# Three attention stages worked in pairs of heads instead of groups of four, with a new order around the key selection

## The edit

The three kinds of heads go through the pair scheme of the latent heads, in helpers that they now share (`head_max`, `head_exp`, `head_probs`, `head_turn`, `head_weigh`, `head_output`).

- A block of query weights is 128 columns of all eight row chunks, one pair: 4, 4 and 8 blocks instead of 6, 6 and 12.
- Masks are products on TensorE in fp32r: identity times causal mask, times window, and, for the selected heads, times the mask that the selection writes. VectorE takes the maximum from PSUM.
- A forgetting head's sums enter by a product over 16 rows: the gate makes each head's logits twice, in rows 0 to 7 and 8 to 15; keys hold (sums, 1), and a copy for each head holds (-1 at its row, its sums). The turn by TensorE and its copy go. The forget weights, twice, are loaded by POOL after the latent projection.
- In the even layer the sliding keys and values are made in pair 2, their rotation in pair 3, and the sliding queries are rotated pair by pair. The first half of the output projection stands ahead of the last pair's values.
- In the odd layer the index queries and the index key are copied, rotated and roped between the projections; the index heads' scores alternate with the first four pairs of queries; keys follow after head 5; the other four pairs of queries are made while VectorE selects keys, and VectorE ropes them between rounds of the selection. All sixteen heads' queries are kept in SBUF (`QT`). Then the eight pairs run without queries.

The core of the diff:

```diff
-Q_PARTS = ((0, 3), (3, 6), (6, 8))
-            def q_groups(name, w, n, at):
-                for g in range(n):
-                    for part, (k0, k1) in enumerate(Q_PARTS):
-                        load(STREAM[name] + 3 * g + part, cols(w, g, at=at)[:, k0:k1, :])
+            def q_pairs(name, w, n, at):
+                for p in range(n):
+                    load(STREAM[name] + p, cols(w, p, P, at))
...
+            pool.wait_ge(w_used, STREAM["wo"] + 8)
+            forget = a["e_w_in_2"][0].rearrange("(k p) n -> p k n", p=P)[:, :, 1536:1536 + FOXH]
+            for j in range(2):
+                pool.dma_start(FG[:, :, j, :], forget).then_inc(in_forget, 16)
...
# VectorE, even layer
+            chain.link(nc.vector.tensor_tensor_scan(CUM[:, :], const("ones")[both, 0:1].broadcast_to([2 * FOXH, S]), LX[:, :],
+                                                    0.0, ALU.mult, ALU.add))
+            nc.vector.tensor_scalar(KS[:, :], CUM[:, :], forget[both, 0:1], forget[both, 1:2], ALU.mult, ALU.add)
+            for h in range(FOXH):
+                nc.vector.tensor_scalar(QS[:, h, :], CUM[:, :], forget[both, 2 + h:3 + h],
+                                        forget[both, 2 + FOXH + h:3 + FOXH + h], ALU.mult, ALU.add).then_inc(fg_vec, 1)
+            for p in range(PAIRS):
...
+                    query_prep(even_block(p + 2))
...
+                for hh in range(2):
+                    head_max(EVEN + 2 * p + hh, SINK[:, 1, 2 * p - 8 + hh:2 * p - 7 + hh] if p >= 4 else None)
...
+                for hh in range(2):
+                    head_probs(EVEN + 2 * p + hh, p >= 4)
...
+                if 4 <= p + 1 < PAIRS:
+                    even_rope(p + 1)
+                if p:
+                    for hh in range(2):
+                        head_output(EVEN + 2 * p - 2 + hh, p - 1, half_of(hh))
...
# VectorE, selection and selected pairs
-            for _ in range(TOPK // 8):
+            for r in range(TOPK // 8):
                 for k0, k1 in Q_TILES:
                     chain.link(nc.vector.max(M8[:, :], W[:, k0:k1]))
                     chain.link(nc.vector.match_replace(W[:, k0:k1], M8[:, :], W[:, k0:k1], TAKEN))
+                if r + 3 < PAIRS:
+                    odd_rope(r + 3)
+                if r + 6 < PAIRS:
+                    query_prep(STREAM["dsq"] + r + 6)
+            nc.vector.tensor_tensor(KEEP, SEL[:, :], const("causal"), ALU.add).then_inc(ox_vec, 1)
+            prep(b)
+            prep(b + 1)
+            for p in range(PAIRS):
+                for hh in range(2):
+                    head_max(ODD + 2 * p + hh)
+                for hh in range(2):
+                    head_probs(ODD + 2 * p + hh)
+                if p:
+                    for hh in range(2):
+                        head_output(ODD + 2 * p - 2 + hh, p - 1, half_of(hh))
...
# TensorE
+            def even_scores(p):
...
+                for hh in range(2):
+                    h = EVEN + 2 * p + hh
+                    pe.wait_ge(at_exp, h - 1)
...
+                        nc.tensor.matmul(bank[:, k0:k1], q[:, at], key[:, 0:n], start=True, stop=False, skip_group_check=True)
+                        if p < 4:
+                            nc.tensor.matmul(bank[:, k0:k1], QS[:, 2 * p + hh, at], KS[:, 0:n], start=False, stop=False,
+                                             skip_group_check=True)
+                            mm = nc.tensor.matmul(bank[:, k1 - P:k1], EYE, AFTER, start=False, stop=True, skip_group_check=True)
+                        else:
+                            mm = nc.tensor.matmul(bank[:, k0:k1], EYE, KEEP[:, k0:k1], start=False, stop=True,
+                                                  skip_group_check=True)
+                    mm.then_inc(at_score, 1)
...
+            def odd_queries(p):
+                c = STREAM["dsq"] + p
+                ready(c)
+                hold(pe, at_qr, odd_rotated(p - 2) if p >= 2 else 0)
...
+            for h in range(IH):
+                hold(pe, ix_act, h - 1)
...
+                if h % 2:
...
+                    odd_queries(h // 2)
+                    if h > 1:
+                        odd_rotate(h // 2 - 1)
...
+            for p in range(4, PAIRS):
+                odd_queries(p)
+                odd_rotate(p - 1)
+            odd_rotate(PAIRS - 1)
...
+            for p in range(PAIRS):
+                for hh in range(2):
+                    odd_scores(p, hh)
+                    if p:
+                        head_turn(ODD + 2 * p - 2 + hh)
+                if p:
+                    odd_weigh(p - 1, 0)
+                    odd_weigh(p - 1, 1)
...
+            pe.wait_ge(at_exp, last + 2)
+            odd_down(0)
+            head_turn(last)
+            head_turn(last + 1)
+            odd_down(1)
+            odd_weigh(PAIRS - 1, 0)
+            odd_weigh(PAIRS - 1, 1)
+            gate_row(2, MOD[:, 64:72])
```

More of the change, by code:

```diff
@@ L36 @@
 FOXH = 8
-N_SMALL = 7
+N_SMALL = 6
 ROUND = 1.5 * 2.0 ** 23
@@ L318, in two_blocks_kernel @@
             CKL = sb("ckv_low", [P, S], F32R, into=stage)
+            FG = sb("forget_weights", [P, DC, 2, FOXH], into=stage)
         with ExitStack() as stage:
@@ new lines, in head_probs @@
+            def head_probs(h, sink=False):
+                r = h % GH
+                dve.wait_ge(at_exp, h + 1)
+                if sink:
+                    chain.link(nc.vector.tensor_tensor(SM[:, r, 2:4], SM[:, r, 2:4], SM[:, r, 4:6], ALU.add))
+                chain.link(nc.vector.reciprocal(SM[:, r, 6:8], SM[:, r, 2:4]))
+                for t, (k0, k1) in enumerate(Q_TILES):
+                    ins = nc.vector.tensor_scalar(PR[r][:, k0:k1], PR[r][:, k0:k1], SM[:, r, 6 + t:7 + t], None, ALU.mult)
+                ins.then_inc(at_prob, 1)
@@ L1507, in _, with query_prep @@
             prep(STREAM["fv"] + 1)
+            def query_prep(c):
+                prep(c, whole(DC * P))
+            query_prep(even_block(0))
             dve.wait_ge(fg_mm, 1)
-            for g in range(2):
-                ins = nc.vector.tensor_scalar(LX[:, g, :], MB[0:4, g * S:(g + 1) * S], FB4[:, g:g + 1], None, ALU.add)
-            ins.then_inc(fg_vec, 1)
+            forget, both = const("forget"), slice(0, 2 * FOXH)
+            dve.wait_ge(in_small, 16 * N_SMALL)
+            nc.vector.tensor_scalar(LX[:, :], ACC[both, 1024:1024 + S], FB16[:, 0:1], None, ALU.add).then_inc(fg_vec, 1)
@@ L1588, in _ @@
+            prep(b + 2)
+            for hh in range(2):
+                head_output(EVEN + 2 * PAIRS - 2 + hh, PAIRS - 1, half_of(hh))
             b = STREAM["ewo"]
@@ L1642, in _ @@
-            ins.then_inc(key_vec, 1)
-            query_parts("dsq", 0)
+            for j in range(2):
+                dve.wait_ge(ox_act, j + 1)
+                half = slice(2 * j, 2 * j + 2)
+                chain.link(nc.vector.tensor_tensor(IQ[:, half, :], T[:, half, :], wide(COSP[:, :], 2), ALU.mult))
+                dve.wait_ge(ox_mm, j + 1)
+                chain.link(nc.vector.tensor_tensor(T[:, half, :], two(scores_of(j)), wide(SINP[:, :], 2), ALU.mult))
+                nc.vector.tensor_tensor(IQ[:, half, :], IQ[:, half, :], T[:, half, :], ALU.add).then_inc(ox_vec, 1)
@@ L2277, in _ @@
-            for j in range(4):
-                down(b + j, chunks_of(OH, j), chunks_of(OL, j), j == 0, j == 3)
+            even_down(2)
+            even_down(3)
             gate_row(1, MOD[:, 40:48])
@@ L2333, in _ @@
-            for g in range(G_DSA, G_DSA + 3):
-                selected_group(g)
-            selected_group(G_DSA + 3, last=True)
-            b = STREAM["owo"]
+                if h == 5:
+                    pe.wait_ge(ox_act, 5)
+                    nc.tensor.matmul(GB[:, :], rot, T[:, 4:6, :].rearrange("p k t -> p (k t)"),
+                                     start=True, stop=True).then_inc(ox_mm, 1)
+                if h % 2:
+                    if h == 1:
+                        pe.wait_ge(ox_act, 3)
+                    odd_queries(h // 2)
+                    if h > 1:
+                        odd_rotate(h // 2 - 1)
@@ L2339, in _ @@
-            for j in range(4):
-                down(b + j, chunks_of(OH, j), chunks_of(OL, j), j == 0, j == 3)
+            odd_down(2)
+            odd_down(3)
             pe.wait_ge(ada_read, 48)
```

855 lines of the change are left out of this document (394 added, 461 removed).

## Baseline

| | us |
|---|---|
| median of 3 runs | 2226.12 (2223.9 to 2229.3) |
| the profiled execution | 2222.51 |
| its span | 2220.6 |
| TensorE busy in the span | 1993.7 (90%) |
| VectorE busy | 1375.4 (62%) |
| ScalarE busy | 995.0 (45%) |
| mean granted clock | 0.951 |

### One profiled run, no edit

How to read it: one execution, slowest core, us unless ns; L and a number is a source line. 1 busy time by engine, 2 the same in 40 slices (tenths; PEclk the granted TensorE clock), 3 DMA queues, 4 the chain that set the end, 5 groups by cost and what they waited for, 6 DMA issues and landing times.

```text
span 2220.6 us, 24598 instructions
## 1 busy us (share of the span) xinstructions
PE 1993.7 (90%) x9647; PEld 1647.9 (74%) x9647; DVE 1375.4 (62%) x1866; ACT 995.0 (45%) x1272; POOL 70.4 (3%) x94
## 2 busy tenths in 40 slices
PE   6999799979998999997986999886779999999995
PEld 5787688758887877886765778675658888877774
DVE  4766666656665656665355754657554445488885
ACT  4334433343435544334334433414444434477774
POOL 1000000000000000000000010000000000000000
PEclk9999899989999999999888899988889999999998
DMA  8677377736771356773123585411156746599994
GB/s 287 228 241 235 110 235 246 240 126 230 247 246 47 104 169 232 245 244 95 53 81 114 180 305 179 138 32 40 75 202 201 236 155 231 190 337 368 358 357 159
DMA packets 294249, 432.79 MB, mean 195 GB/s; under 512 B 12099, under 2 KB 245894, under 8 KB 293878
## 3 DMA queue, kind: packets, MB, share of 16 engines
q1 hardware_dynamic: 274144, 356.65, 48.4%
q0 software_dynamic: 17792, 66.99, 8.5%
q10 hardware_dynamic: 2198, 7.58, 0.9%
HBM read 422.27 MB, written 14.68 MB: 197 GB/s over the span
## 4 chain that ended last, share of the span: by engine, by line
PE 73%; issue 10%; DVE 9%; ACT 5%; DMA 1%; ACTq 0%; POOLq 0%; POOL 0%; DVEq 0%; SPq 0%
PE acc L1834 8%; PE acc L1835 8%; PE acc L1836 8%; PE gate_bank L1834 7%; PE gate_bank L1836 7%; PE gate_bank L1835 7%; PE up_bank L1834 6%; PE up_bank L1836 6%; PE up_bank L1835 6%; DVE w_low L1140 3%; ACT w_high L686 2%; PE acc L1972 1%; PE turn_bank L1946 1%; DMA raw<-in_e_ffn_up 1%; ACT normed_rows L692 1%
## 5 line engine op out<-in xcount | busy, mean ns | idle before, releaser
L1140 DVE TENSOR_TENSOR w_low<-raw,w_high 128x2048 fp32r<-128x2048 f32 (+2 forms) x380 | 779.5, 2060 | 499.6 <-ACT w_high L686 499.3
L686 ACT CAST w_high<-raw 128x2048 fp32r<-128x2048 f32 (+2 forms) x380 | 652.0, 1725 | 616.4 <-PE acc L1836 291.9
L1834 PE MATMUL acc<-w_high,hidden_high 128*128 128x512 f32 x682 | 275.7, 404 | 16.5 <-DVE hidden_low L1773 9.4
L1835 PE MATMUL acc<-w_low,hidden_high 128*128 128x512 f32 x682 | 269.9, 396 | 0.0
L1836 PE MATMUL acc<-w_high,hidden_low 128*128 128x512 f32 x682 | 268.9, 394 | 0.0
L1834 PE MATMUL gate_bank<-w_high,u_high 128*128 128x512 f32 (+2 forms) x620 | 247.0, 398 | 19.2 <-DVE w_low L1140 8.4
L1836 PE MATMUL gate_bank<-w_high,u_low 128*128 128x512 f32 (+2 forms) x620 | 240.0, 387 | 0.0
L1835 PE MATMUL gate_bank<-w_low,u_high 128*128 128x512 f32 (+2 forms) x620 | 239.7, 387 | 0.0
L1834 PE MATMUL up_bank<-w_high,u_high 128*128 128x512 f32 (+1 forms) x588 | 228.6, 389 | 0.0
L1836 PE MATMUL up_bank<-w_high,u_low 128*128 128x512 f32 (+1 forms) x588 | 226.9, 386 | 0.0
L1835 PE MATMUL up_bank<-w_low,u_high 128*128 128x512 f32 (+1 forms) x588 | 226.8, 386 | 0.0
(11 more groups left out here) (431 smaller groups left out, 2753.3 us busy)
## 6 DMA issues: line engine op xcount, KB each, us to landing
raw<-in_o_exp_gate SPq DMA_DIRECT2D x80, 512.0 KB, 4.8
raw<-in_o_exp_up SPq DMA_DIRECT2D x80, 512.0 KB, 6.1
raw<-in_o_exp_down SPq DMA_DIRECT2D x40, 1024.0 KB, 6.2
raw_ada<-in_e_ada_w POOLq DMA_DIRECT2D x24, 1024.0 KB, 5.5
raw_ada<-in_o_ada_w POOLq DMA_DIRECT2D x24, 1024.0 KB, 5.5
raw<-in_ffn_pre_wg SPq DMA_DIRECT2D x44, 512.0 KB, 5.5
raw<-in_ffn_pre_wu SPq DMA_DIRECT2D x44, 512.0 KB, 6.9
raw<-in_ffn_pre_wd SPq DMA_DIRECT2D x22, 1024.0 KB, 8.2
```

The source lines that it names most:

```text
L686: ins = nc.scalar.copy(dst(WH[c % RING]), src(RAW[RAW_SLOT[c]]))
L1140: ins = nc.vector.tensor_tensor(dst(WL[c % RING]), src(RAW[RAW_SLOT[c]]), dst(WH[c % RING]).bitcast(F32), ALU.subtract)
L1834: nc.tensor.matmul(to, sh, mh, start=first, stop=False, **kw)
L1835: nc.tensor.matmul(to, sh, ml, start=False, stop=False, **kw)
```

## Expected

The prediction took TensorE's waits for VectorE in the two attention stages as the bound. The profiled 2222.5 us less gains of 36.7 and 16 gave 2169.8, stated as 2170; range 2158 to 2184, or 2152 to 2196 for 8 in 10.

## Measured

Run time went down by 2.5%.

The changed kernel takes 2171.73 us (median of 4 runs, 2169.78 to 2172.93), against 2227.2 us (median of 4) for the kernel before; the ratio is 0.9753 (95% interval 0.9736 to 0.977), some 55 us less. The forecast was 2170. The total came out where the prediction put it, in part by luck: its even stage missed by 10 us, its odd stage by 5 the other way, and 5 came from parts that it did not count.

A forecast was written before the change was run, and what follows sets the result against it.

The forecast's parts named there:

- the hole: First attention stage, old four-head groups: TensorE waits for VectorE's scaled probabilities, 15.2 us, of which 12.9 in one wait.
- the ring of 8.45: Sliding pairs 4 to 6: steps through VectorE and ScalarE plus hand-overs take 8.45 us, longer than TensorE's 7.4.
- The alternation's price: Forgetting scores: alternating 128 and 16 rows adds 0.87 us a head, making 4.8 a pair; bounds 3.04 and 4.8.
- The clock term: First attention stage: 3 us for some pairs whose clock falls during forgetting scores, bounds 0 and 12.
- The end of the even stage: Pair 7 to its last exponential 7.4 us, then a tail of projection, last transposes and values, and gate row, 26.55.
- The selection: Second attention stage: eight rounds, 13.6 us, plus VectorE's ropes, splits and waits inside; ends 12 us later than before.
- The selected pairs: Second attention stage, eight pairs without queries: first 3.7 us, second 4.15, six at a ring of 5.0.
- the 4 us for a start at the low level: Second attention stage: TensorE, idle ten microseconds before the first selected pair, starts at the low clock, costing 4 us.
- A: Rival: overlap better than priced, with no alternation extra, no clock loss, sliding pairs at 7.4 us; 2152 us, chance 0.17.
- B: Rival: the clock stays low in the selected stage, whose pairs have only short products; 2202 us, chance 0.11.
- D: Rival: query blocks of 512-byte rows land in 7.1 us, not 4 to 5, so come late; 2186 us, chance 0.05.
- C: Rival: slower than before, the low clock level in over half of both attention stages; 2264 us, chance 0.04.

The follow-up runs named there:

- pad128: The changed kernel with the forgetting sums' product over 128 rows for 16, rows 16 to 127 zeros: 2159.76 us.
- turn_first: The changed kernel with ScalarE copying the previous pair's turned probabilities ahead of the exponentials in the sliding pairs: 2167.88 us.
- even_late: The changed kernel with the output projection block's split moved to the end of sliding pairs 6 and 7, from ahead of their maxima: 2167.8 us.
- grouped: The changed kernel with each forgetting head's products ordered as both key products, both sums' products, both masks: 2161.35 us.
- no_sums: The changed kernel without the product that adds a forgetting head's sums to its scores: 2156.69 us.

## Looking back

### Why the prediction was right, and where it was not

Both stages, term by term, from the profiled execution (even from the forget gate's start, odd from the first index query product):

| step | predicted | measured |
|---|---|---|
| even: to the first score | 19.0 | 18.85 |
| pair 0 | 8.5 | 11.22 |
| pairs 1 and 2 | 28.0 | 29.16 |
| pair 3 | 11.7 | 14.74 |
| pairs 4 to 6 | 26.4 | 27.73 |
| pair 7 and projection | 33.95 | 39.00 |
| clock (counted apart) | 3 | in the rows above |
| even, sum | 130.6 | 140.70 |
| odd: projections | 38.0 | 41.0 |
| from there to the selection's end | 48.5 | 48.3 |
| to the output projection | 41.5 | 37.8 |
| output projection | 26.7 | 26.4 |
| clock (counted apart) | 4 | in the rows above |
| odd, sum | 158.7 | 153.50 |

- *The mechanism was right.* The pairs close the hole: TensorE's idle time in the even pairs falls from 29.7 to 10.7 us, and the sliding pitch of 8.3 to 8.6 is the ring of 8.45. The forget weights landed in 6.7 us, long before the gate, and cost nothing, as counted.
- *The alternation's price was right* (4.8 a pair counted, 4.57 measured at full clock), and its cause is now shown by three kernels: the change of rows. In pair 2 it is hidden behind another wait, which the sum did not have.
- *The clock term was mis-sized.* I counted 3 us "for some pairs that fall" between bounds of 0 and 12; pad128 puts it at 7.6 in the forgetting pairs of the profiled execution and at 4.5 in two others. Taking the value of a few pairs was the weak choice: in rows of before such scores had ended at 0.50, and nothing in the new pairs took that away.
- *The end of the even stage was mis-sized by 5.* The ring was priced for its length only. In pair 7 ScalarE's rounding of a block (1.90), VectorE's (2.29), then the maxima stand in series, and the copy that lets TensorE go on stands behind the exponentials; the clock is low from just behind that wait of 4.1 on, and the projection's first quarter takes 8.04 us, for 5.88 in turn_first. even_late and turn_first take these away one by one.
- *The selection was right*: 26.0 us (1471.73 to 1497.73) for 25.5, and so was the point that this is the change's own cost: undoing half of it gives 6.8 back. The index path wins nothing ahead of it: the projections end 3.0 later than counted, for which no cause is shown, and the selection starts 2.2 later.
- *The selected pairs were over-priced.* I added maximum, exponentials, copy, exponentials, scaling and low halves in a row to 5.0. The pitch is 4.35, because the second head's maximum and exponentials run beside the first head's. And the 4 us for a start at the low level were counted on top of VectorE's two splits: the first pair's scores end at 1501.2 and TensorE then waits until 1503.8 behind the splits, so only the second pair shows the low clock, 5.59 for 4.35. No run shows a cost of 4.
- *Of the rivals* none came. A: the forgetting scores took 2.26 us a head and not 1.5. B: from 1508 to 1535 the selected pairs have a clock of 1.00 (line below), and TensorE goes round the banks with short pauses there, busy for 24.94 of 27.00 us. D: the 512-byte rows land in 3.9 to 4.0 us, and TensorE waits for no landing. C's condition held in part, at 0.50 in three of four forgetting pairs, but nowhere near half of both stages. That the total was met to 2 us is luck: the even stage's 10 us were balanced by 5 in the odd stage and 5 outside both.

```profile
1508.00:1535.00 27.00, 24.94 (x162) 22.45 (x161) 21.17 (x76) 19.93 (x76) 0.00 (x0) 1.00 0.00 1
```

### What to carry to other kernels

Where products over few rows alternate with products over 128, count a price for each change of rows and ask at once what the clock will do; padding the few rows with zeros cost nothing that shows here and won 12 us. Where another engine ends last, as in pair 2, the price is hidden. A ring must be written down with each engine's order in it: what stands in series only by program order (a copy behind exponentials, a split ahead of a maximum) is not a bound but an edit. And check a forecast stage by stage: this one was within 2 us in total with a stage off by 10.

### What was not expected of the hardware

- A change between products over 16 and over 128 rows costs 0.19 us, at 128 and 256 columns alike, and is gone with zero rows added.
- With such changes the granted clock fell to 0.50 while TensorE was busy all the time (4.00 of 4.00 us); with half as many changes (grouped), with 128 rows (pad128) or without the product (no_sums) it did not fall in pairs 0, 1 and 3.
- The same program in the same stage took 136.06 or 140.70 us by whether the clock fell in pair 1 and for how much of pair 3 and the projection. What decides that was not settled.
- A POOL subtraction of 128 x 2048 takes 4.5 us (VectorE: 2.25) and stops VectorE's operations on two SBUF inputs until it ends. Beside the even projection's blocks it also stopped a TENSOR_SCALAR of 128 x 2 from SBUF to SBUF (3.88 and 4.40 us for 0.23), between the maxima of pairs 6 and 7.
